# Latent attention heads: sums of squares, their turns and the turned keys one step later

**Profiler page.** One profiled execution on the slowest core, in us unless ns is written; L12 is line 12 of the kernel. 1 busy time (PEld: TensorE's weight loads), 2 busy tenths in 40 slices (PEclk: granted clock), 3 DMA queues, 4 the chain that ended last, 5 costly groups with the idle time before them and its releaser, 6 DMA issues. The chain is left out here.

```text
span 2623.7 us, 37382 instructions
## 1 busy us (share of the span) xinstructions
PE 2527.7 (96%) x12150; PEld 2059.0 (78%) x12150; DVE 1738.1 (66%) x2659; ACT 1310.6 (50%) x2483; POOL 1113.9 (42%) x839
## 2 busy tenths in 40 slices
PE   7999999999999999999999999999899999999999
PEld 5867777667888888888787777778687888888887
DVE  6677787855766666478664377777648665664595
ACT  6567677744433333445654366666545333333443
POOL 2044554311466566555312333331003665565554
PEclk9999999999999999999999999999899999999999
DMA  4111110153222232774302000000242323234843
GB/s 145 43 31 33 33 33 9 33 183 106 81 101 107 96 116 84 237 237 149 103 23 57 14 20 22 21 21 21 93 171 76 117 100 104 100 112 147 282 125 117
DMA packets 182796, 242.76 MB, mean 93 GB/s; under 512 B 31376, under 2 KB 105872, under 8 KB 182672
## 3 DMA queue, kind: packets, MB, share of 16 engines
q1 hardware_dynamic: 182672, 241.19, 27.8%
HBM read 175.60 MB, written 65.54 MB: 92 GB/s over the span
## 5 line engine op out<-in xcount | busy, mean ns | idle before, releaser
L2385 POOL TENSOR_TENSOR l0s_run_lo<-l0s_run,l0s_run_hi 128x512 fp32r<-128x512 f32 (+2 forms) x120 | 143.5, 1196 | 213.6 <-DVE l0s_run_hi L2538 213.6
L477 POOL TENSOR_TENSOR l1f_wd_lo<-l1f_d,l1f_wd_hi 128x512 fp32r<-128x512 f32 x77 | 107.7, 1399 | 105.3 <-ACT l1f_wd_hi L552 105.3
L477 POOL TENSOR_TENSOR l0f_wd_lo<-l0f_d,l0f_wd_hi 128x512 fp32r<-128x512 f32 x77 | 110.5, 1437 | 95.2 <-ACT l0f_wd_hi L552 95.1
L84 PE MATMUL banks<-l0f_T_hi,l0f_op_hi 128*128 128x512 f32 x352 | 137.1, 390 | 1.1 <-DVE l0f_T_lo L697 1.1
L84 PE MATMUL banks<-l1f_T_hi,l1f_op_hi 128*128 128x512 f32 x352 | 137.1, 390 | 1.0 <-DVE l1f_T_lo L697 1.0
L86 PE MATMUL banks<-l0f_T_hi,l0f_op_lo 128*128 128x512 f32 x352 | 137.0, 389 | 0.0
L86 PE MATMUL banks<-l1f_T_hi,l1f_op_lo 128*128 128x512 f32 x352 | 137.0, 389 | 0.0
L85 PE MATMUL banks<-l1f_T_lo,l1f_op_hi 128*128 128x512 f32 x352 | 136.9, 389 | 0.0
L85 PE MATMUL banks<-l0f_T_lo,l0f_op_hi 128*128 128x512 f32 x352 | 136.9, 389 | 0.0
L439 POOL TENSOR_TENSOR l1f_s<-l1f_raw 128x512 f32<-128x512 f32 x44 | 66.6, 1513 | 157.6 <-DMA l1f_raw<-in_w_ffn_gu_dram 133.6
L509 ACT ACTIVATE l1f_op_hi<-l1f_s 128x512 fp32r<-128x512 f32 x88 | 55.2, 632 | 140.4 <-PE banks L86 140.4
(11 more groups left out here) (536 smaller groups left out, 8417.9 us busy)
## 6 DMA issues: line engine op xcount, KB each, us to landing
l0f_raw<-in_w_ffn_gu_dram SPq DMA_DIRECT2D x22, 1024.0 KB, 5.0
l1f_raw<-in_w_ffn_gu_dram SPq DMA_DIRECT2D x22, 1024.0 KB, 5.0
l0f_a_raw<-hidden_rows SPq DMA_DIRECT2D x77, 256.0 KB, 4.0
l1f_a_raw<-hidden_rows SPq DMA_DIRECT2D x77, 256.0 KB, 3.4
hidden_rows<-l0f_hid SPq DMA_DIRECT2D x44, 256.0 KB, 2.0
l0f_d<-in_w_ffn_down_dram SPq DMA_DIRECT2D x44, 256.0 KB, 5.0
hidden_rows<-l1f_hid SPq DMA_DIRECT2D x44, 256.0 KB, 2.0
l1f_d<-in_w_ffn_down_dram SPq DMA_DIRECT2D x44, 256.0 KB, 5.0
```

Of the source, the lines that this page charges most:

```text
L84: pe.matmul(out, l_hi, r_hi, start=first, stop=False, skip_group_check=True)
L477: pool.tensor_tensor(wd_lo[g % RING][:], held[HELD_AT[DOWN[p][1]]][i][:], as_f32(wd_hi[g % RING][:]), ALU.subtract).then_inc(wd_lo_done, 1)
L2385: pool.tensor_tensor(run_lo[x % NR][:, f:HALF], run[x % NR][:, f:HALF], as_f32(run_hi[x % NR][:, f:HALF]), ALU.subtract).then_inc(run_spli ...
```

**Timings so far.**

| | us |
|---|---|
| median of 3 runs | 2620.39 (2619.34 to 2625.88) |
| profiled execution, its own time | 2625.42 |
| its span in the profile | 2623.7 |
| TensorE busy | 2527.7 (96%) |
| VectorE busy | 1738.1 (66%) |
| ScalarE busy | 1310.6 (50%) |
| GpSimd busy | 1113.9 (42%) |
| 1620 to 1690 us: TensorE / VectorE / ScalarE busy, of 70 | 66.50 / 56.01 / 46.87 |

**Task.**

```python
q = (_rms(c_q, mla_q_norm[j]) @ mla_w_q_up[j]).reshape(b, s, N_MLA_HEADS, MLA_QK)
kv = (_rms(c_kv, mla_kv_norm[j]) @ mla_w_kv_up[j]).reshape(b, s, N_MLA_HEADS, MLA_NOPE + MLA_V)
k = jnp.concatenate([kv[..., :MLA_NOPE], k_rope_h], axis=-1)
v = kv[..., MLA_NOPE:]
q, k = _rms(q, mla_g_qn[j]), _rms(k, mla_g_kn[j])
q = jnp.concatenate([q[..., :MLA_NOPE], _rope(q[..., MLA_NOPE:], positions)], -1)
k = jnp.concatenate([k[..., :MLA_NOPE], _rope(k[..., MLA_NOPE:], positions)], -1)
o = _causal_softmax_attn(q, k, v)      # heads first
```

**Change tried.** In `extras`, for every round but the first round's own preparation, `ss 0`, `rq 0`, `kturn 0`, `kturn 1` and `ss 1`, `rq 1`, `kturn 3` go one step later, `qnorm 1` goes with `rq 1`, and `q 2 0` goes from step 12 to the head of step 13. `qnorm 0` stays in step 12, now ahead of `kturn 1`. Nothing else changes.

```diff
     extras = {0: ["q 0 0", "q 0 1"], 1: ["v1", "q 0 2"], 3: ["kv 0"], 4: ["kv 1"], 5: ["kv 2", "ksum 0"],
-              6: ["kv 3", "knorm 0", "wk"], 7: ["q 1 0", "ksum 1", "q 1 1", "q 1 2", "knorm 1"], 8: ["ss 0"],
-              9: ["rq 0"], 10: ["kturn 0"], 11: ["kturn 1"], 12: ["qnorm 0", "q 2 0", "wq 0"], 13: ["q 2 1", "v0"], 15: ["q 2 2"],
-              16: ["q 3 0"], 17: ["q 3 1", "q 3 2"], 18: ["wq 1", "kturn 2"], 19: ["ss 1"],
-              20: ["rq 1", "qnorm 1"], 21: ["kturn 3"]}
+              6: ["kv 3", "knorm 0", "wk"], 7: ["q 1 0", "ksum 1", "q 1 1", "q 1 2", "knorm 1"], 9: ["ss 0"],
+              10: ["rq 0"], 11: ["kturn 0"], 12: ["qnorm 0", "kturn 1", "wq 0"], 13: ["q 2 0", "q 2 1", "v0"], 15: ["q 2 2"],
+              16: ["q 3 0"], 17: ["q 3 1", "q 3 2"], 18: ["wq 1", "kturn 2"], 20: ["ss 1"],
+              21: ["rq 1", "qnorm 1"], 22: ["kturn 3"]}
```

**Predicted.** The prediction took TensorE to bound the stage, with waits of 9.6 us going and about 8 and 1 us coming back, about 1 us net gain. It forecast 2619 us, range 2612.5 to 2625.5.

**After the run.** New time over old: 1.0082, so slower.

The change took 2641.9 us (median of 5 runs, 2638.76 to 2647.96) against 2619.34 us for the kernel before in the same runs; the ratio estimated from the single runs is 1.0082, 95% interval 1.0067 to 1.0097. The profiled execution spans 2646.3 us instead of 2623.7, and 20.3 of these 22.6 us lie in the head loop, from the weight load of its first causal mask product to that of its last (386.1 us against 365.8). Outside it nothing was changed, and yet the six traces of this document differ there by up to 7 us (2253.1 to 2260.2). So the parts are compared by the head loop, and a difference of whole runs can be some us more or less.

The account below looks back on a forecast made before the run.

Parts of the forecast that it names:

- 9.6 us of waits would go: TensorE, head loop, five rounds: waits of both sums of squares and the second key turn vanish, 4.6 + 2.8 + 2.2 us.
- a new wait of 1.2 to 1.9 us a round would come before the query unit: TensorE's query unit waits for VectorE's split of the second turned keys; in five rounds 6 to 9.5 us.
- the high end: Upper estimate of the query unit's new wait, 1.9 us: VectorE's split lands near 1687.1 us, query unit due near 1685.2.
- The low end of the range: Lower estimate of the query unit's new wait, 1.2 us: VectorE's split lands near 1686.4 us, query unit due near 1685.2.
- the last key turn, one step nearer to the next round, would cost 0 to 2 us in all: The last key turn comes closer to the next round's first query unit, worth 0 to 2 us.
- nothing else would wait: Head loop: the sum held only the removed waits, the query unit's new wait and the last key turn's cost.
- a wait costs its own length: TensorE in the head loop: the sum priced waits at their length, with no further term.
- worst case of 17.5 us: Split wait 2.5 us a round, turn before next round another 1 us; 17.5 - 9.6, 2628 us; slower had chance 0.08.

**Why the prediction was wrong.**

The forecast was 2619 us, no change; measured was +0.82%. **The main cause:** the first third of the third query unit was moved behind the second key turn with only a short step between. All these units share one PSUM bank, so TensorE waits for VectorE's split of the turned keys (the write of their lower half): five waits of 2.2 to 2.3 us, 11.2 us in all. After four of them the granted clock of the engine fell to half for a time (a dip), 1.7 us lost each time, 6.8 us more. With this part of the change alone the kernel took 2632.74 us against 2624.4 (ratio 1.0037) and its head loop 14.4 us more; with the other half alone, the second head's sum, turn and last key turn one step later, 2630.89 us (ratio 1.003) and 11.4 us more. The whole change adds 20.3 us to the head loop.

- *That 9.6 us of waits would go* was right. The sum of squares' waits for the split (4.6 us) and for the squares (3.5 us in five rounds) went, and the second turn's fell by 1.4 us: 9.5 us. The sum came out in part by luck: two of its three waits had been counted in four rounds (all three are 10.6 us in five), and the second turn's was to go whole, where 1.1 us of it stayed.
- *That a new wait of 1.2 to 1.9 us a round would come before the query unit* was the right mechanism, sized too low. It measured 2.2 to 2.3 us, outside the range. VectorE's queue was read correctly: with the split put ahead of the query norm, the wait fell to 1.64 us. The split ended 2.6 us after the maximum began, and the high end had taken 2.7. The low end of the range took the split to land where the norm chain had ended before, while it stands behind that chain; and TensorE was through with the short step 0.6 us after the maximum began (1692.32 to 1692.9), not 0.8 us.
- *That the last key turn, one step nearer to the next round, would cost 0 to 2 us in all* failed: four waits of 0.85 to 1.0 us, 3.6 us. The split stands here behind the maximum over 1024 keys. VectorE after the change:

```profile
1656.12 1.22 DVE L1212 TENSOR_REDUCE l1aa_raw_nmx<-banks 128x1 f32<-128x1024 f32 x1
...
1657.45 0.74 DVE L3268 SCALAR_TENSOR_TENSOR l1a_kt_lo<-banks,l1a_gcol,l1a_kt_hi 128x512 fp32r<-128x512 f32 x1
```

  And TensorE's query unit behind it:

```profile
1658.25 0.51 PE L84 MATMUL banks<-cq_hi,l1a_wq_hi 128*128 128x512 f32 x1 [0.86 <-DVE l1a_kt_lo L3268]
```

- *That nothing else would wait* failed, and with it a term was left out of the sum. The second head's sums are copied out by ScalarE. The copy used to be listed ahead of an exp; one step later it is listed behind one that waits for a row maximum. ScalarE before the change (the bracket is idle time and its releaser):

```profile
1640.64 0.60 ACT L3167 ACTIVATE l1a_q_sq<-banks 128x512 f32<-128x512 f32 x1 [0.83 <-PE banks L3347]
...
1642.18 0.99 ACT L1181 ACTIVATE l1aa_p<-banks,l1aa_nmx,l1a_rq 128x768 f32<-128x768 f32 x1 [0.36 <-DVE l1aa_nmx L1217]
```

  And after it:

```profile
1649.71 0.99 ACT L1181 ACTIVATE l1aa_p<-banks,l1aa_nmx,l1a_rq 128x768 f32<-128x768 f32 x1 [1.91 <-DVE l1aa_nmx L1217]
...
1650.69 0.58 ACT L3167 ACTIVATE l1a_q_sq<-banks 128x512 f32<-128x512 f32 x1
```

  TensorE had the sums ready at 1648.1 and waited 1.1 us for this copy, 4.8 us in five rounds; the waits of the next scores for an exp grew from 2.3 to 3.8 us. The Trainium skill, "TensorE: Matmul & The Clock Gate", section "Architectural detail: the array is 16× 32×32, not 1× 128×128", calls the queues of ScalarE and VectorE strictly first in, first out. The trace agrees: the copy, ready at 1648.1, starts at 1650.69, as the exp ends.
- *That a wait costs its own length*, as the sum took it, failed, and this is the largest term that was left out. After 2.2 us of idle time the granted clock was 0.50 (1.2 GHz) from 1696 to 1698 us and 0.91 in the next 2 us, 1.7 us lost a dip. With TensorE kept at work through the same wait the dips were gone and the head loop was 6.4 us shorter. The same page of the Trainium skill, section "What's actually happening", has two levels of the clock, set by how busy the engine has been. The rows agree: the engine had stood still from 1692.9 to 1695.1 us, and 0.50 followed, as in four of the five rounds.

The sum in five rounds: new waits 11.2 + 3.6 + 4.8 + 1.5 = 21.1 us, waits that went 9.5 us, dips 6.8 us, so +18.4 us of the 20.3 us. The head loop as one stretch, from its first causal mask product to its last (its length, the busy time of TensorE, weight load, VectorE, ScalarE and GpSimd, then the granted clock, DMA share and GB/s), before the change:

```profile
1497.25:1863.27 366.02, 341.70 (x2004) 285.39 (x2004) 284.82 (x685) 237.98 (x558) 97.87 (x101) 0.99 0.09 24
```

And after it:

```profile
1499.09:1885.29 386.20, 350.41 (x2005) 291.64 (x2005) 286.11 (x685) 236.57 (x558) 98.49 (x101) 0.96 0.09 23
```

TensorE stood still 11.5 us longer, which the waits account for (21.1 - 9.5 = 11.6), and was busy 8.7 us longer, 6.8 of it in the dips. So the other 1.9 us are busy time, not idle time; where they lie was not traced. The forecast had 9 us of losses where there were 28, and its worst case of 17.5 us still had neither the copy behind the exp nor the clock.

**What to carry to other kernels.**

When a piece of work moves to another step, read its new place in the program of every engine that takes part, not only on the one that waits: what stands ahead of it there (a row maximum, an exp that waits) sets when it is done, and the work between it and its consumer must be at least that long. On an engine that runs at its full clock, price a new wait of about 2 us at its length and, as an estimate from these runs, up to 1.7 us more for the slower clock behind it: seven of the ten waits of 2.0 to 2.3 us in two traces (the change, and its query part alone) brought that loss. Filling such a wait with useless products took back the second part here, not the first.

**What the runs showed that was not expected.**

- Shorter waits brought no fewer dips of the clock in the one trace there is. With the split ahead of the norm, waits of 1.64 us instead of 2.2 us had six dips in the trace, against four in the change. Two of the six came after the group of waits of 1.1, 0.7 to 0.8 and 0.9 to 1.0 us at the end of a round, which brought none in the change itself, and a dip in two of four rounds where the second head's units alone were moved. That execution took longest of its five, at a mean granted clock of 0.986 against up to 0.993, so the others may have had fewer dips; whether the shorter wait saves time stays open.
- A wait of the same length does not always bring a dip: the first round of the change waited 2.29 us and its clock stayed at 1.00; the four later ones waited 2.2 us and each had one. With the second key turn and the query third moved alone, the waits were 2.0 to 2.1 us, and the first, third and fifth had a dip, the second and fourth none. What decides this was not settled.
